# All of V as three fp32r products, U's low half added by an identity product, and one operation for the second 128 tokens' rows

**Trace summary.** One profiled execution on the slowest core, in us unless ns is written; L12 is line 12 of the kernel. 1 busy time (PEld: TensorE's weight loads), 2 busy tenths in 40 slices (PEclk: granted clock), 3 DMA queues, 4 the chain that ended last, 5 costly groups with the idle time before them and its releaser, 6 DMA issues.

```text
span 1619.3 us, 21659 instructions
## 1 busy us (share of the span) xinstructions
PE 1522.3 (94%) x7040; PEld 1212.5 (75%) x7040; DVE 1360.9 (84%) x2463; ACT 769.0 (47%) x1241; POOL 1042.5 (64%) x732
## 2 busy tenths in 40 slices
PE   7999999999999999999799889989899899899997
PEld 5877778888878888888677667667677677677675
DVE  6487766688989999899499889989889899889897
ACT  4545433334455555544454445444455354444453
POOL 6633222445877777788577777767667677777760
PEclk8999998999999999999899999999899999999999
DMA  9325445224768989898699889989889899899892
GB/s 351 104 89 182 166 166 194 92 79 143 245 203 257 306 269 304 274 318 275 249 343 368 333 332 358 354 334 373 322 327 376 316 367 368 322 347 372 337 378 88
DMA packets 219582, 444.57 MB, mean 275 GB/s; under 512 B 22360, under 2 KB 128984, under 8 KB 219232
## 3 DMA queue, kind: packets, MB, share of 16 engines
q1 hardware_dynamic: 174432, 309.04, 54.7%
q0 software_dynamic: 45056, 134.38, 22.0%
HBM read 407.68 MB, written 35.67 MB: 274 GB/s over the span
## 4 chain that ended last, share of the span: by engine, by line
PE 54%; DVE 23%; issue 9%; another core or an unknown queue 6%; ACT 4%; DVEq 3%; DMA 2%; ACTq 0%; SPq 0%
PE ps L1782 7%; PE ps L1783 7%; PE ps L1784 7%; PE ps L1865 5%; DVE wlo L1432 5%; PE ps L1531 4%; PE ps L1533 3%; PE ps L1532 3%; DVE wlo L1467 3%; DVE acc L1457 3%; DVE ps L1457 3%; PE ps L1866 3%; DVEq L1444 2%; DVE prod L1425 2%
## 5 line engine op out<-in xcount | busy, mean ns | idle before, releaser
L645 POOL TENSOR_TENSOR wlo<-raw,whi 128x1024 fp32r<-128x1024 f32 x178 | 428.5, 2421 | 294.5 <-ACT whi L724 294.2
L1865 PE MATMUL ps<-acts,whi 128*128 128x512 f32 x1024 | 394.0, 421 | 70.7 <-DVE usum L1477 57.7
L687 POOL DMA_INDIRECT rows<-w_stream,row_at x256 | 338.8, 1324 | 150.4 <-DVE ps L1457 71.5
L1865 PEld LDWEIGHTS ps<-acts,whi 128*128 128x128 f32 x1024 | 204.1, 199 | 137.6 <-DVE usum L1477 70.8
L1866 PE MATMUL ps<-acts,wlo 128*128 128x256 f32 x1024 | 298.3, 291 | 0.0
L693 POOL DMA_INDIRECT coef<-gelu_spill,coef_at x256 | 247.4, 967 | 78.0 <-issue 78.0
L1457 DVE SCALAR_TENSOR_TENSOR ps<-rows,coef,ps 128x1024 f32<-128x1024 f32 x252 | 256.6, 1018 | 11.1
L724 ACT ACTIVATE whi<-raw 128x1024 fp32r<-128x1024 f32 x176 | 186.3, 1060 | 150.1 <-PE ps L1784 103.4
L1866 PEld LDWEIGHTS ps<-acts,wlo 128*128 128x128 f32 x1024 | 205.6, 201 | 2.8
L1782 PE MATMUL ps<-whi,acts 128*128 128x512 f32 x512 | 200.1, 391 | 2.8 <-DVE gate_lo L1347 2.2
L1783 PE MATMUL ps<-wlo,acts 128*128 128x512 f32 x512 | 199.6, 390 | 0.0
(11 more groups left out here) (255 smaller groups left out, 2746.3 us busy)
## 6 DMA issues: line engine op xcount, KB each, us to landing
raw<-w_stream SPq DMA_DIRECT2D x304, 512.0 KB
values_in<-w_stream SPq DMA_DIRECT2D x128, 512.0 KB
ada<-w_ada SPq DMA_DIRECT2D x32, 512.0 KB, 4.2
gelu_spill<-gout SPq DMA_DIRECT2D x64, 256.0 KB
gate_spill<-gblock SPq DMA_DIRECT2D x8, 2048.0 KB, 10.3
gates<-gate_spill SPq DMA_DIRECT2D x32, 512.0 KB
ada<-w_ada SPq DMA_DIRECT2D x32, 256.0 KB, 7.2
rows<-w_stream,row_at POOLq DMA_INDIRECT x256
```

The costliest lines, as they stand in the source:

```text
L645: g.tensor_tensor(wlo[:, s, :], raw[:, s, :], whi[:, s, :].bitcast(F32), ALU.subtract)\
L687: g.indirect_dma_start(rows[slot][:, :], None, w_front.rearrange("c p n -> (c p) n"), bass.IndirectOffsetOnAxis(row_at[:, t * P + n:t * P ...
L1865: mm(ps[:, 6, :].rearrange("p (n t) -> p n t", n=2), wh, acts[:, :, k, 0:HALF], start=k == 0, stop=False)
```

**Timings so far.**

| what | value |
|---|---|
| three executions, median (range) | 1631.15 us (1622.9 to 1631.65) |
| profiled execution, its own time | 1621.15 us |
| its span | 1619.3 us |
| PE, DVE, ACT, POOL busy over the span | 94%, 84%, 47%, 64% |
| mean rate of all transfers over the span | 275 GB/s |
| highest rate in the page's 40 slices | 378 GB/s |
| steps of the last stage in 1000 to 1500 us (count of L1477) | 76 |
| timeline 1210 to 1228 us: 16 products of one `again`, start to the next product | 2.8 us |
| the same: a pair of fp32r products 512 wide, start to start | 0.46 us |
| the same: the four fp32 passes of an odd tile (L1847) | 1.88 us |

**Computes.**

```python
def chunk(args):                      # 128 tokens
    ht, it, gt = args                 # activations, expert indices, gates
    u = eu[it]
    a = jax.nn.gelu(jnp.einsum('ckd,cd->ck', u, ht), approximate=False) * gt
    return jnp.einsum('ck,ckd->cd', a, ev[it])
...
x = x + g2[:, None, :] * y2
```

**Change tried.** Odd tiles of V had their second 512 columns multiplied in plain fp32 (`value`); now every tile takes three fp32r products over all 1024 columns. The low half of U, which ScalarE copies out of PSUM, is no longer added by VectorE: TensorE adds it in place by a product with an identity matrix, issued between the two halves of the previous tile's V products, and gelu reads PSUM. U has two banks by turns, so the sum of the second 128 tokens' rows moves out of PSUM to SBUF (`acc`) and is updated in one operation of 1024 elements.

```diff
-        value = at("value", 22, [P, D - SPLIT], F32)
-        usum = at("usum", 24, [P, 2, HALF], F32)
-        ulow = at("ulow", 26, [P, 2, HALF], F32)
+        ulow = at("ulow", 24, [P, 2, HALF], F32R)
+        ident_r = at("ident_r", 26, [P, P], F32R)
...
-        sums = [ps[:, 4:6, :].rearrange("p b n -> p (b n)"), ps[:, 7, :]]
-        u_again = [ps[:, 6, n * HALF:(n + 1) * HALF] for n in range(2)]
+        sums = [ps[:, 4:6, :].rearrange("p b n -> p (b n)"), acc[:, 1, :]]
+        def u_again(e, n):
+            return ps[:, 6 + e % PAIRED, n * HALF:(n + 1) * HALF]
...
-                width = split_width(e)
-                a.activation(value_hi[:, s % PAIRED, 0:width], values_in[:, s, 0:width], ACT.Copy).then_inc(value_hi_ready, 1)
-                if not whole(e):
-                    a.activation(value[:, :], values_in[:, s, SPLIT:D], ACT.Copy).then_inc(values_ready, 1)
+                a.activation(value_hi[:, s % PAIRED, :], values_in[:, s, :], ACT.Copy).then_inc(value_hi_ready, 1)
...
-                a.activation(ulow[:, e % 2, :], u_again[1], ACT.Copy).then_inc(u_low_taken, 1)
+                a.activation(ulow[:, e % 2, :], u_again(e, 1), ACT.Copy).then_inc(u_low_taken, 1)
...
-                a.activation(gelu_of(e), usum[:, e % 2, :], ACT.Gelu).then_inc(gelu_done, 1)
+                a.activation(gelu_of(e), u_again(e, 0), ACT.Gelu).then_inc(gelu_done, 1)
...
-                parts = [(slice(0, D), sums[0])] if t == 0 else \
-                    [(slice(BANK, D), acc[:, 1, BANK:D]), (slice(0, BANK), sums[1])]
-                for some, so_far in parts:
-                    total = acc[:, t, some] if n == NK - 1 else so_far
-                    if n == 0:
-                        last = v.tensor_scalar(total, row[:, some], factor, None, ALU.mult)
-                    else:
-                        last = v.scalar_tensor_tensor(total, row[:, some], factor, so_far, ALU.mult, ALU.add)
-                last.then_inc(row_added, 1)
+                total = acc[:, t, :] if n == NK - 1 else sums[t]
+                if n == 0:
+                    v.tensor_scalar(total, row, factor, None, ALU.mult).then_inc(row_added, 1)
+                else:
+                    v.scalar_tensor_tensor(total, row, factor, sums[t], ALU.mult, ALU.add).then_inc(row_added, 1)
...
-            def add_again(e):
-                dve.wait_ge(u_low_taken, e + 1)
-                v.tensor_tensor(usum[:, e % 2, :], u_again[0], ulow[:, e % 2, :], ALU.add).then_inc(u_added, 1)
...
+            def add_low(e):
+                pe.wait_ge(u_low_taken, e + 1)
+                mm(u_again(e, 0), ident_r[:, :], ulow[:, e % 2, :], start=False, stop=True,
+                   skip_group_check=True).then_inc(u_added, 1)
+
             def v_tile(e, s, final=False):
-                if whole(e):
-                    split_products(e, 1, final)
+                last = split_products(e, 1, final)
+                if final:
+                    last.then_inc(dense_done, 1)
                 else:
-                    pe.wait_ge(prod_ready, e + 1)
...
+                    add_low(e + 1)
                 split_products(e, 0, final).then_inc(dense_done if final else values_used, 1)
             def again(e, s):
-                if e > 0:
-                    pe.wait_ge(u_added, e)
-                else:
-                    pe.wait_ge(gelu_done, NK + 1)
+                pe.wait_ge(gelu_done, NK + 1 + e)
```

More of the change, by code:

```diff
@@ L80 @@
 DENSE_ORDER = (4, 5, 6, 7, 0, 1, 2, 3)
-TURNED_ORDER = (0, 1, 3, 2)
+TURNED_ORDER = (0, 1, 2, 3)
 POOL_LO = 2
@@ L374, in build @@
         u_low_taken = sem("u_low_taken")
+        ident_ready = sem("ident_ready")
         u_first_done = sem("u_first_done")
@@ L383, in build @@
         values_loaded = [sem(f"values_loaded{s}") for s in range(RING)]
-        values_ready = sem("values_ready")
         value_hi_ready = sem("value_hi_ready")
@@ L481, in values_load @@
                 if not isinstance(e, int) or e >= RING:
-                    if not whole(e - RING):
-                        sp.wait_ge(values_ready, halves_left(e - RING))
                     sp.wait_ge(value_lo_ready, e - (RING - 1))
@@ L955, in prod_hi @@
                 a.activation(phi[:, s % PAIRED, :], prod[:, s % PAIRED, :], ACT.Copy).then_inc(phi_ready, 1)
+            a.activation(ident_r[:, :], ident[:, :], ACT.Copy).then_inc(ident_ready, 1)
             def v_step(e, q, s, chunk=True, take=True):
                 act.wait_ge(chunk_used, e + (C_E + 1))
-                a.activation(ulow[:, e % 2, :], u_again[1], ACT.Copy).then_inc(u_low_taken, 1)
+                a.activation(ulow[:, e % 2, :], u_again(e, 1), ACT.Copy).then_inc(u_low_taken, 1)
                 if chunk:
@@ L1465, in make_value_lo @@
                 dve.wait_ge(value_hi_ready, e + 1)
-                width = split_width(e)
-                v.tensor_tensor(value_lo[:, e % PAIRED, 0:width], values_in[:, e % RING, 0:width],
-                                value_hi[:, e % PAIRED, 0:width].bitcast(F32), ALU.subtract).then_inc(value_lo_ready, 1)
+                v.tensor_tensor(value_lo[:, e % PAIRED, :], values_in[:, e % RING, :],
+                                value_hi[:, e % PAIRED, :].bitcast(F32), ALU.subtract).then_inc(value_lo_ready, 1)
             def prod_lo(e):
@@ L1481, in _ @@
                 due = [(n, t) for n in range(rows_done(e), rows_done(e + 1)) for t in range(PAIR)]
-                add_again(e)
                 for n, t in due[:1]:
@@ L1864, in again @@
                     wh, wl = weights(s % PAIRED, k)
-                    mm(ps[:, 6, :].rearrange("p (n t) -> p n t", n=2), wh, acts[:, :, k, 0:HALF], start=k == 0, stop=False)
-                    last = mm(u_again[0], wl, ahi[:, k, 0:HALF], start=False, stop=k == DK - 1)
+                    mm(ps[:, 6 + e % PAIRED, :].rearrange("p (n t) -> p n t", n=2), wh, acts[:, :, k, 0:HALF],
+                       start=k == 0, stop=False)
+                    last = mm(u_again(e, 0), wl, ahi[:, k, 0:HALF], start=False, stop=k == DK - 1)
                 last.then_inc(chunk_used, 1)
@@ L1874, in _ @@
                 again(e, e)
+            pe.wait_ge(ident_ready, 1)
+            add_low(0)
             for e in range(NK - PAIRED):
@@ L1885, in _ @@
             pe.wait_ge(row_added, PAIR * NK)
-            for pair in TURNED_ORDER[:-1]:
+            for pair in TURNED_ORDER[:2]:
                 turn(pair)
             v_tile(NK - 2, NK - 2)
-            pe.wait_ge(u_added, NK)
-            turn(TURNED_ORDER[-1])
+            for n, pair in enumerate(TURNED_ORDER[2:]):
+                pe.wait_ge(gelu_done, 2 * NK + 1 + n)
+                turn(pair)
             v_tile(NK - 1, NK - 1, final=True)
```

**Predicted.** It took VectorE's fixed order of work and late transfers to bound the last stage. 0.25 us less a step times 128 is 32 us; the three runs' median less some 30 us gave 1602 us, between 1578 and 1627.

**Outcome.** Slower: a run takes 1.1% more time than it did.

The change made the kernel slower: 1645.35 us (median of 18 runs, 1625.66 to 1656.63) against 1623.27 us (18 runs, 1615.44 to 1641.21) for the kernel before on the same chip, a ratio of 1.011 with a 95% interval of 1.0081 to 1.0138. All ratios here are of fast runs alone (two slow runs of the changed kernel and one of the kernel before are left out), so they can differ a little from the quotient of the medians, here 1.0136. Measured once more, beside later experiments, the changed kernel gave 1.0098 (1.0062 to 1.0134).

The account below looks back on a forecast made before the run.

Parts of the forecast that it names:

- The duration counting: VectorE, last stage: no sum of U, wider low part of V, one row sum; 0.35 us less a step, counted as 0.25.
- the path is thus relieved: Last stage: VectorE's saving shortens the whole step from 6.6 to about 6.35 us, 32 us over 128 steps.
- TensorE at 5.7 us a step before and after: TensorE, last stage: twelve fp32r products, `again` and the identity product stay near 5.7 us a step.
- The term worth 32 us: Last stage: 0.25 us less a step, times 128, is 32 us.
- tiles still in flight: Last stage: ScalarE's 58.1 us of waits marked remote, in 20 long pieces, were taken for transfers that come late.
- The prediction's way to the other side: Last stage: stalls move to late tiles, full engines miss each other; 0.1 us more a step, 1644 us; slower: chance 0.08.

**Why the prediction was wrong.**

The prediction was 1602 us (1578 to 1627), faster with a chance of 0.76; measured were 1645.35 us, 1.1% slower.

**The main cause.** The loss comes from the part on the odd tiles: their second half as three fp32r products, with the wider high and low parts that this needs. With only that part taken back (plain fp32 product on TensorE, narrow high and low parts on ScalarE and VectorE) the kernel measured 0.9922 of the kernel before, against 1.011 for the whole change. So this part costs about 1.9%, some 31 us (the two ratios come from two chips; on the second, the changed kernel without gelu's wait for the identity product took 1614.03 us against 1576.43), and the identity product, the two banks and the single row operation together gain 0.8%. The cost comes in stalls and not in the steps between them, which got shorter. Either half of the part is enough for it: with VectorE's low part alone made wide under the fp32 product the kernel took 1.008, with it alone made narrow under the three fp32r products 1.0143. (Each ratio is to the kernel before on its own chip.)

**The duration counting was right, the step that failed was "the path is thus relieved".** The prediction took 0.35 us by durations, counted as 0.25 us, off VectorE's work in a step and carried it into the step's length: 6.6 to 6.35 us, 32 us in all. VectorE's durations came out as forecast (1219 ns for the wide low part, 1278 ns for the one row sum), and where VectorE sets the pace a step fell from 5.76 to 5.57 us, 0.19 us against the forecast 0.25. But a quiet step, one without a stall, took 5.76 us before and takes 5.72 us now, with TensorE's products back to back. The prediction itself had TensorE at 5.7 us a step before and after. That number was the answer: with VectorE relieved, TensorE sets the pace at once, at nearly the length that the step already had. The term worth 32 us was worth 0.04 times 128, some 5 us; a shorter quiet step needed a faster TensorE as well. And the rest of the mean step of 6.6 us, the stalls, was carried over as if it stayed the same: it grew, and the mean step is 6.85 us now (73 in 500 us).

**The transfers were not a bound.** The prediction read a rate of 344 to 361 GB/s at a share of 0.91 to 0.96, and long waits marked remote, as tiles still in flight. Three measurements speak against it. With 124 tile loads of 512 KB left out, the transfers' share fell to 0.76 to 0.79 in the changed kernel and the times moved little: 0.9958 (0.9924 to 0.9992) for the kernel before, 1.0106 for the changed one (1.0098 with all its loads). With the fp32 product back, the transfers gave 378 GB/s over 100 us, and the page of the kernel before had that rate in one of its slices already. And in the timeline a wait marked remote was for a late release by TensorE: the identity product ends at 1050.60 us, gelu, which waits for no transfer, starts at 1054.47 us. A share of 0.91 to 0.96 was thus no proof that the transfers held the kernel up.

**What fills the difference is stalls.** Between quiet steps of 5.7 us the changed kernel has steps of 7 to 14 us, which begin with releases by TensorE that come late, by 3.9 and 4.8 us in the one followed by its records. From 900 to 1500 us the stalls cost the kernel before about 82 us and the changed one about 97 us. On another chip, where the kernel before is some 30 us faster, it was 48 us with the fp32 product put back, against 91 us for the changed kernel without gelu's wait for the identity product and 64 us for the kernel before with a loop on TensorE. The 48 us stand beside the longest quiet step of all (5.87 us), so what the fp32 product gains is wholly in fewer stalls: in three of six stretches of 100 us TensorE was busy throughout. A part of each stall is TensorE's clock: after TensorE had stood idle it fell to half for a few us. The mean granted clock over these 600 us was 0.96 before and 0.95 after, by an estimate 24 and 30 us of the time lost. In the stall that was looked at the clock was still full while the releases were late, so it lengthens a stall and doesn't start it. The prediction's way to the other side, that "the stalls only move from VectorE's queue to late tiles" and full engines miss each other more often, had the outcome nearly to the microsecond (1644 us) with slower at a chance of 0.08. That it would be late tiles was wrong, and the 0.1 us a step behind the number was a guess, so the match is in part luck.

**What the stalls are not.** Each of these was tried by an experiment of its own. Not the new wait of gelu for the identity product: without it the kernel took 1.0142. Not the loading of TensorE's code: with its steps in a hardware loop, which leaves no block of its instructions to be moved, the changed kernel took 1.0244 and the kernel before 1.0037. The Trainium skill, in "Runtime: NRT & Kernel Launch", section "Instruction fetch mechanics", calls the cost of going on to the next 16 KiB block mostly hidden; the traces have blocks of 16 KB every 28 us or so, and agree as far as that leaving them out made neither kernel faster. What the loop itself costs wasn't measured apart. Not the load on the transfers, as said. Not VectorE's length by itself: with its low part narrow again but twelve fp32r products on TensorE, the kernel took 1.0143. Yet with the fp32 product on TensorE, 0.27 us more a step on VectorE cost 1.6% (0.9922 to 1.008). The gain needs both the fp32 product on TensorE and the short low part on VectorE.

**What stays open.** Why TensorE's releases come late, and why a plain fp32 product in every second tile makes it rarer, isn't settled. An explanation at hand is that a TensorE which paces the step at 5.87 us, with VectorE well below it, meets whatever causes them less often; it was only argued, and the distance between the two engines can't be all of it. With three fp32r products and the narrow low part VectorE's own step is 5.31 us at its fastest, 0.41 us under TensorE's 5.72, and 85 us were lost; with the fp32 product and the wide low part the distance is smaller, 5.57 under 5.87, and 66 us were lost. The odd tiles in fp32 with a spacer in place of the product, a slower TensorE without fp32, and ScalarE's copies varied alone were not tried.

**What to carry to other kernels.**

Before the relief of one engine is carried into the step's length, take the quiet step from the timeline and set it against each engine's own work in it: where a second engine needs the same time, the relief is worth next to nothing. Split a mean step into the quiet one and the stalls, because the two react to different things, and a version with slower quiet steps can be the fastest. A wait marked remote names no cause: look at which release the waiting instruction needs, and leave bytes out once before the transfers are taken for a bound. And look at the granted clock behind a stall: it can make the stall longer than the wait that began it.

**What the runs showed of the hardware that was not expected.**

TensorE's releases reached ScalarE 3.9 and 4.8 us after the product's recorded end, while TensorE's records went on without a gap; in quiet steps gelu starts 0.03 to 0.04 us after the recorded end. Behind such a stall the granted clock was 0.59 from 1060 to 1064 us, and pairs of fp32r products started up to 0.84 us apart in place of 0.46. In the stage before (400 to 765 us), with TensorE 98 to 100% busy, in a hardware loop, no wait of ScalarE is marked remote.

A plain fp32 product in every second tile, with the narrower high and low parts, made the quiet step 0.15 us longer and the kernel 1.9% faster. And the looped form of TensorE's steps, without any transfer of its instructions, was slower than the written-out one, 1.0244 against 1.0098 to 1.011 (on another chip), which no trace here explains.
